# Softmax scaling of the wide token tiles of two attention branches: from VectorE to ScalarE

**Profiler page.** How to read it: one execution, slowest core, us unless ns; L and a number is a source line. 1 busy time by engine, 2 the same in 40 slices (tenths; PEclk the granted TensorE clock), 3 DMA queues, 4 the chain that set the end, 5 groups by cost and what they waited for, 6 DMA issues and landing times.

```text
span 2620.9 us, 38028 instructions
## 1 busy us (share of the span) xinstructions
PE 2473.1 (94%) x13452; PEld 2049.6 (78%) x13452; DVE 1505.3 (57%) x3239; ACT 1134.9 (43%) x2267; POOL 104.1 (4%) x178
## 2 busy tenths in 40 slices
PE   7999898999999899999999999989999988999998
PEld 5887687788778688888778877868878777888886
DVE  4668776672775555552265786757547555455423
ACT  5356563652644532222243564646346445222222
POOL 3000000000001100000000000000000101000000
PEclk8999998999999899999989999989999988999999
DMA  4221122123124013333322211221221420233332
GB/s 117 89 89 33 49 65 57 57 59 96 48 79 131 25 57 96 96 97 93 81 81 73 74 33 57 65 57 56 75 79 42 129 73 25 75 97 98 94 97 69
DMA packets 343960, 193.98 MB, mean 74 GB/s; under 512 B 29825, under 2 KB 339206, under 8 KB 343174
## 3 DMA queue, kind: packets, MB, share of 16 engines
q1 hardware_dynamic: 340512, 178.02, 23.7%
q0 software_dynamic: 2224, 13.67, 1.5%
q10 hardware_dynamic: 1078, 0.36, 0.1%
HBM read 184.69 MB, written 7.34 MB: 73 GB/s over the span
## 4 chain that ended last, share of the span: by engine, by line
PE 83%; DVE 8%; issue 4%; ACT 4%; POOL 1%; DMA 1%; DVEq 0%; POOLq 0%; ACTq 0%; SPq 0%
PE acc L1220 65%; PE o_acc L1220 5%; PE turn L1389 3%; PE scores L1220 3%; PE scores L1276 2%; ACT w_hi L772 2%; DVE ring L1960 1%; DVE w_lo L1702 1%; PE scores L1374 1%; DVE p_lo L1801 1%; PE o_acc L1298 1%; PE scores L1291 1%; PE scores L1375 1%; PE scores L1434 1%; DVE ring L1768 1%
## 5 line engine op out<-in xcount | busy, mean ns | idle before, releaser
L1702 DVE TENSOR_TENSOR w_lo<-w_f,w_hi 128x1024 fp32r<-128x1024 f32 x336 | 411.5, 1225 | 562.0 <-ACT w_hi L772 561.6
L1220 PE MATMUL acc<-h_hi,w_hi 128*128 128x512 f32 x1712 | 683.9, 399 | 11.1 <-DVE h_lo L1742 4.8
L1220 PE MATMUL acc<-h_hi,w_lo 128*128 128x512 f32 x1712 | 676.4, 395 | 0.0
L1220 PE MATMUL acc<-h_lo,w_hi 128*128 128x512 f32 x1712 | 676.3, 395 | 0.0
L772 ACT ACTIVATE w_hi<-w_f 128x1024 fp32r<-128x1024 f32 x336 | 353.7, 1053 | 267.7 <-PE acc L1220 262.2
L1220 PEld LDWEIGHTS acc<-h_hi,w_hi 128*128 128x128 f32 x1712 | 326.3, 191 | 73.4 <-issue 8.5
L1220 PEld LDWEIGHTS acc<-h_hi,w_lo 128*128 128x128 f32 x1712 | 325.6, 190 | 68.3
L1220 PEld LDWEIGHTS acc<-h_lo,w_hi 128*128 128x128 f32 x1712 | 326.4, 191 | 60.1
L825 ACT ACTIVATE p_hi<-turn 128x128 fp32r<-128x128 f32 (+3 forms) x356 | 149.3, 419 | 272.5 <-PE turn L1389 271.6
L1801 DVE TENSOR_TENSOR p_lo<-turn,p_hi 128x128 fp32r<-128x128 f32 (+3 forms) x356 | 165.8, 466 | 73.8 <-ACT p_hi L825 72.4
L913 ACT ACTIVATE ring<-ring,neg_max 128x128 f32<-128x128 f32 (+2 forms) x352 | 188.8, 536 | 37.7 <-DVE neg_max L1960 36.9
(11 more groups left out here) (311 smaller groups left out, 3758.1 us busy)
## 6 DMA issues: line engine op xcount, KB each, us to landing
w_f<-in_ffn_w_in_dram SPq DMA_DIRECT2D x88, 512.0 KB, 3.8
w_f<-in_w_gate_dram SPq DMA_DIRECT2D x64, 512.0 KB, 4.0
w_f<-in_w_in_dram SPq DMA_DIRECT2D x62, 512.0 KB, 3.8
w_f<-in_w_branch_dram SPq DMA_DIRECT2D x32, 512.0 KB, 3.4
w_f<-in_ffn_w_out_dram SPq DMA_DIRECT2D x32, 512.0 KB, 4.0
w_f<-in_w_out_dram SPq DMA_DIRECT2D x16, 512.0 KB, 4.1
w_f<-in_ffn_w_out_dram SPq DMA_DIRECT2D x16, 384.0 KB, 3.4
x_spill<-trunk POOLq DMA_DIRECT2D x2, 2048.0 KB, 7.7
```

Of the source, the lines that this page charges most:

```text
L1220: ins = nc.tensor.matmul(dst, a, b, start=(n == 0 and not added), stop=(n == count - 1))
L1702: nc.vector.tensor_tensor(w_lo[:, u % 2, :], w_f32[:, u % 2, :], w_hi[:, u % 2, :].bitcast(F32), ALU.subtract).then_inc(w_ready, 1)
```

**Timings so far.**

| | before |
|---|---|
| median of three runs | 2618.49 us |
| the profiled execution | 2622.67 us |
| its span in the trace | 2620.9 us |
| TensorE busy | 2473.1 us (94%) |
| VectorE busy | 1505.3 us (57%) |
| ScalarE busy | 1134.9 us (43%) |
| chain that ended last | PE 83%, DVE 8%, issue 4%, ACT 4% |

**Computes.**

```python
NSA_HEADS, SEQ, NSA_WINDOW, NSA_TOP_N, DEPTH = 8, 512, 512, 8, 2
...
    p2 = jax.nn.softmax(s2.reshape(B, Qb, Hk, G, n_top * NSA_SEL_LEN), axis=-1).reshape(s2.shape)
    o_s = jnp.einsum('bqhgnl,bqhnld->bqhgd', p2.astype(vsel.dtype), vsel)
...
    o_w = banded_attention(q, k_w, v_w, pos, NSA_WINDOW, slopes)
    return gates[..., 0:1] * o_c + gates[..., 1:2] * o_s + gates[..., 2:3] * o_w
```

**Change tried.** In `SEL` and `WIN` the scaling of token tiles 2 and 3 (384 and 512 keys) leaves VectorE. VectorE multiplies the reciprocal of the sum by the gate, one column, in place, and signals `over_gated`; ScalarE scales the tile by that column between its exponential of the next step and its copy of the high part, and signals `act_divided`, for which TensorE waits ahead of the transposes of these tiles. `divided_at` and `scaled_at` count the two semaphores. The other tiles and passes are computed as before.

```diff
--- before.py
+++ after.py
@@ -379,6 +379,8 @@
         sink_added = sem("sink_added")
         inverted = sem("inverted")
         divided = sem("divided")
+        over_gated = sem("over_gated")
+        act_divided = sem("act_divided")
         out_high = sem("out_high")
         nsa_out = sem("nsa_out")
         head_done = sem("head_done")
@@ -486,6 +488,25 @@
             v, c = (v_hi, h - GROUP + 1) if h < H - 1 else (v_lo, 1)
             return v[:, :, c * P:(c + 1) * P]
 
+        WIDE_ROWS = 2
+
+        def by_scalar(ps, s):
+
+            return ps in (SEL, WIN) and s % NT >= NT - WIDE_ROWS
+
+        def divided_at(l, ps, s):
+
+            h, i = divmod(s, NT)
+            rest = NT - WIDE_ROWS
+            if ps in (SEL, WIN):
+                return l * (4 * NHD - 2 * WIDE_ROWS * H) + rest * (HB[ps.name] + h) + i + 1
+            return l * (4 * NHD - 2 * WIDE_ROWS * H) + 4 * HB[ps.name] - 2 * WIDE_ROWS * H + s + 1
+
+        def scaled_at(l, ps, s):
+
+            h, i = divmod(s, NT)
+            return l * (2 * WIDE_ROWS * H) + WIDE_ROWS * (HB[ps.name] + h) + i - (NT - WIDE_ROWS) + 1
+
         def raw_at(l, u, j):
 
             return l * (8 * NU) + j * 16 + 16 * (u // 2 + 1)
@@ -947,6 +968,11 @@
                             stage(n)
                     if s < ps.steps:
                         probabilities(s)
+                    if 1 <= s <= ps.steps and by_scalar(ps, s - 1):
+                        t = s - 1
+                        p = ring[:, t % RING, 0:ps.keys(t % NT)[1]]
+                        act.wait_ge(over_gated, scaled_at(l, ps, t))
+                        nc.scalar.activation(p, p, ACT.Copy, scale=over_sum[:, t % 4:t % 4 + 1]).then_inc(act_divided, 1)
                     if 1 <= s <= ps.steps:
                         high(s - 1)
                     for n, (name, k) in enumerate(ps.filler):
@@ -1384,7 +1410,10 @@
                 def turn_probs(s):
                     n, w = ps.tiles(s % NT)
                     bank = turn_bank(l, ps.name, 0, s)
-                    pe.wait_ge(divided, st + (s + 1))
+                    if by_scalar(ps, s):
+                        pe.wait_ge(act_divided, scaled_at(l, ps, s))
+                    else:
+                        pe.wait_ge(divided, divided_at(l, ps, s))
                     for t in range(n):
                         ins = nc.tensor.transpose(bank[0:w, t * P:(t + 1) * P], ring[:, s % RING, t * w:(t + 1) * w],
                                                   ident[:, :])
@@ -1975,7 +2004,10 @@
                     nc.vector.reciprocal(over_sum[:, c], total).then_inc(inverted, 1)
                     dve.wait_ge(inverted, st + (s + 1))
                     p = ring[:, s % RING, 0:ps.keys(i)[1]]
-                    if ps.gate is None:
+                    if by_scalar(ps, s):
+                        nc.vector.tensor_tensor(over_sum[:, c], over_sum[:, c], coef[:, ps.gate, i, h:h + 1],
+                                                ALU.mult).then_inc(over_gated, 1)
+                    elif ps.gate is None:
                         nc.vector.tensor_scalar(p, p, over_sum[:, c], None, ALU.mult).then_inc(divided, 1)
                     else:
                         nc.vector.tensor_scalar(p, p, over_sum[:, c], coef[:, ps.gate, i, h:h + 1], ALU.mult,
```

**Outcome.** Run time went up by 1.8%.

The kernel with the change takes 2663.72 us (median of four runs, 2660.81 to 2668.35), against 2618.39 us (2615.28 to 2619.13) of the kernel before in the runs beside them. The ratio is 1.0177, with a 95% interval from 1.0159 to 1.0195: 45 us slower. The forecast of slower was right, its 11 us (2629 us, range 2611 to 2645 us) a quarter of what came.

What follows compares the result with a forecast made beforehand. The prediction took TensorE to set the pace: 16 us of stalls plus 3 us for weight splits and evictions, less about 8 us from VectorE's relief, made 11 us slower, 2629 us, between 2611 and 2645 us.

Steps and rivals of the forecast that it cites:

- What bounds the kernel there: Selected and sliding attention loops: TensorE sets the pace, busy 45.32 of 46.00 us, then 45.73 of 52.00 us.
- The mechanism of the first stall: Transposes of the 384-wide tile start some 0.7 us later, because ScalarE's scaling stands behind the next step's exponential.
- one stall a head: Attention loops: 512-wide tile's stall smaller, TensorE being late and the next exponential narrow; 0.5 us a head, 32 heads, 16 us.
- The weight splits: Attention loops: weight splits and evictions that fall between add an estimated 3 us.
- the second stall: The stall after the 384-wide tile's, smaller because TensorE is then late itself and the next exponential is narrow.
- The price of a scaling: ScalarE's 384-wide scaling, priced by the copy of the same size: 0.49 us, ending at about 246.75.
- The relief of VectorE: Attention loops: 64 scalings of about 0.5 us each leave VectorE, which gives back about 8 us.

**Why the prediction had the direction right and the size wrong.**

**The cause.** The change cost 45 us because TensorE, which sets the pace of these loops, has to wait for the scaled tile on ScalarE, where it stands behind the exponential of the next step and, in 14 of 32 heads, behind a weight split too. TensorE's transposes waited 50.7 us for it in 62 of 64 cases. The kernel before with copies of the same length on ScalarE, for which nobody waits, took 2614.27 us, no longer than without them (2617.52 us); once TensorE had to wait for those copies it took 2664.15 us. With the scalings moved ahead of the exponential, and all work kept, the kernel with the change took 2628.31 us. The first two of these runs rule out ScalarE's load, and the third shows that the place in the order makes most of the loss.

The Trainium skill, "PSUM — Partial Sum Buffer", section "Engine vs sequencer instructions", states that the queues of ScalarE and VectorE are strict FIFO. The traces agree: ScalarE's scaling starts at 267.26 us and at 269.40 us, each time at the overlap with the read of the sum that ends the exponential ahead of it, in both circles of the sliding pass that were measured.

**How the 45 us add up.** TensorE's idle time before the transposes grew from 31.5 to 71.1 us, some 40 us, and that before the product with the values fell from 7.7 to 3.1 us. That leaves 35 us of waiting. Between the same matmuls of the two traces the loops of both layers take 45.7 us longer; 34.6 us of that is idle time of TensorE and 11.1 us busy time, with the same instructions. The rest of the kernel ran some 4 us shorter in this execution, so that the two profiled spans differ by 41 us. The longer busy time goes with the granted clock, which stood at half of full speed for some 10 us around the switch of the two passes in each layer, where it had been 1.00. With copies on ScalarE for which nobody waited it did so for some 3 us in each layer, and TensorE was busy 2476.7 us; with the same copies and the wait it was some 10 us again, and 2482.7 us. But with the 512-wide tile alone on ScalarE, and 27.9 us of waits for it, the clock did not fall there, so that waits alone do not settle it. The prediction had no term for the clock.

**What bounds the kernel there: right.** The prediction said that TensorE sets the pace, since it was busy 45.32 of 46.00 us in the selected pass. The added waits of TensorE did come through to the time: 50 us for the wait alone.

**The mechanism of the first stall: right.** It said that the transposes of the 384-wide tile would start some 0.7 us late, and that ScalarE's circle would take about 2.0 us against 1.4 to 1.6 us of TensorE's work. After the change the circle takes 2.21 us against 1.51 us, and TensorE waits 0.70 us. In the selected pass, with more work of TensorE in a step, it is 0.45 us; with the longer waits at the ends of the passes (1.42 to 1.95 us) the mean is 0.78 us.

**The step that failed: one stall a head.** The prediction held that the stall of the 512-wide tile would be small because TensorE would be late itself by then and the next exponential is narrow. It charged 0.5 us a head for both tiles, 16 us, and 3 us for weight splits and evictions that fall between. Over both layers the 384-wide tile waits in 32 of 32 cases with 25.0 us in all, and the 512-wide in 30 of 32 with 25.7 us. Before, the scalings of these two widths on VectorE made the transposes wait 8.6 us, so the growth is 42 us where the prediction had 19. A late TensorE gives no slack here, because ScalarE is late with it: its copy of the high part (0.49 us) starts only when the late transposes end, and the exponential (0.49 us with its sum) and the scaling (0.71 us) stand behind that copy. The circle was 2.25 us again, against 1.89 us of TensorE's work. With the 512-wide tile alone on ScalarE the kernel took 2637.74 us, 20 us more than before; so each of the two widths pays for itself.

**The weight splits: too small a term, and most of the second stall.** Where no split stood between, in the middle of the passes, the second stall was indeed the smaller one, 0.15 to 0.42 us. In 14 of 32 heads ScalarE made the high part of the filler's weights (1.05 us) ahead of the narrow exponential; the circle was 3.19 us against 1.88 us of TensorE's work, and the waits were 1.08 to 1.34 us, 16.7 us in all. Against the mean of 0.31 us without one, that makes an estimated 12 us for the splits, where the prediction gave 3 us. This is read from the traces; no run took the splits out of the way.

**The price of a scaling: 0.11 us short, without effect.** The prediction priced the 384-wide scaling by a copy of that width out of PSUM, 0.49 us; from SBUF to SBUF it took 0.60 us, and the 512-wide one 0.71 us, against 0.48 and 0.55 us on VectorE. The stall hardly felt it, by luck: the scaling starts 0.10 us before the read of the sum ends (267.26 against 267.36 us), and so ends 0.50 us behind it. The Trainium skill, "ScalarE: Activation LUTs", section "What ACT_TABLE_LOAD costs", gives 280 ns and 0.833 ns an element for an activation with one operand that is a pointer to a column, which makes an estimate of 0.60 and 0.71 us; the trace agrees.

**The relief of VectorE: 8 us forecast, nothing found.** With the waits on ScalarE in place and VectorE's scalings kept, the kernel took 2664.15 us; with VectorE relieved, 2663.72 us. The time that VectorE saved became waiting: its wait for ScalarE's high part grew from 72.4 to 132.7 us over the kernel, and to 110.9 us where it kept its scalings. The Trainium skill, "Perfetto Trace Analysis", section "Optimizing Scalar/DVE Operations", says that if VectorE "is saturated, offloading some work to Scalar (or even GPSIMD) may make sense". VectorE's busy share of 84% in one stretch looked like such a case, and the runs here show that it was not the limit: doing less on it gave nothing so long as TensorE's input came later.

**What stays open.** With the scaling ahead of the exponential some 10 us are still lost. In its trace the loops of the two layers are 10.1 us longer than before, 6.5 us of it idle time of TensorE and 3.5 us busy time at a lower clock. TensorE's waits for scaled tiles are 17.1 us there, 11.3 us of them in heads with a weight split ahead of the scaling, and the transposes wait another 4.7 us for VectorE's low part, for which they did not wait before. No run tried the split in another place. Why the granted clock falls at the switch was not tried either.

**What to carry to other kernels.**

Before a step of a pipeline moves to an engine with idle time, write down what stands ahead of it in that engine's order, the work that comes only now and then (here the weight split) included, and add it to the step's own duration; the idle share of the engine tells nothing of that. If the engine also consumes what the waiting engine makes, the two form a circle, and a stall is paid anew in every turn, so count the circle against the pacing engine's work once per moved tile. A cheap test tells load from latency: add dummy work of the same length that nobody waits for, then let the pacing engine wait for it.

**What the runs showed of the hardware.**

A scaling from SBUF to SBUF on ScalarE takes longer than a copy of the same width out of PSUM: 0.60 against 0.49 us for 384 columns, 0.71 against 0.60 us for 512. Most of that goes with the operand, a column by which it scales, and not with the place it reads from: of 512 columns, an eviction out of PSUM took 0.59 us without such a column and 0.68 to 0.69 us with one, a copy from SBUF 0.63 us without one. And 64 activations with 42 us in all fitted into the gaps of a ScalarE that runs such a loop without any cost in time (2614.27 against 2617.52 us).
